# Normalised rows turned by a transposing transfer in the first stage of a hybrid encoder layer

**Trace summary.** The page is one execution under the profiler, slowest core; times in us unless marked ns, Lnnn a source line. Parts: engine busy times, 40 slices in busy tenths (PEclk is TensorE's granted clock), DMA queues, the critical chain, the costliest instruction groups (busy, mean ns, idle before and its releaser), DMA issues.

```text
span 3422.5 us, 61820 instructions; the slowest of 8 cores (3391.5 to 3422.5 us)
## 1 busy us (share of the span) xinstructions
PE 3029.7 (89%) x19672; PEld 1538.5 (45%) x19672; DVE 2097.2 (61%) x3726; ACT 1288.8 (38%) x2025; POOL 1472.5 (43%) x1817
## 2 busy tenths in 40 slices
PE   0999999998999865978899999999999999999778
PEld 0555544444444432444454545444454445445333
DVE  4377776676678581266565756556565656656563
ACT  2566555555555541123232333323232332323221
POOL 0245544345445332154363535535462544536441
PEclk9999999999999987989999999999999999999988
DMA  7554555476566535332746456373745546374444
GB/s 236 177 169 161 167 171 189 149 235 215 202 203 222 162 107 202 137 117 94 239 161 199 164 190 205 123 243 138 224 171 182 185 166 215 143 237 159 152 147 142
DMA packets 176555, 607.51 MB, mean 178 GB/s; under 512 B 39408, under 2 KB 53872, under 8 KB 148080
## 3 DMA queue, kind: packets, MB, share of 16 engines
q1 hardware_dynamic: 176240, 603.56, 53.0%
HBM read 479.11 MB, written 124.39 MB: 176 GB/s over the span
## 4 chain that ended last, share of the span: by engine, by line
PE 64%; DVE 13%; DMA 10%; issue 7%; ACT 3%; POOL 1%; SPq 1%; DVEq 1%; ACTq 0%; POOLq 0%
PE ps L693 60%; DMA xres<-x 6%; DVE ps L1188 4%; DVE Xr L1125 2%; PE ps L715 1%; DVE ps L1183 1%; PE ps L736 1%; DMA xtA<-w_feat 1%; ACT L937 1%; PE ps L904 1%; DVE hnA L1128 1%; SPq L596 1%; POOL S L1442 1%; DMA hnB<-hn_st 1%; DVE S L1125 1%
## 5 line engine op out<-in xcount | busy, mean ns | idle before, releaser
L693 PE MATMUL ps<-wr,hnB 128*128 128x512 bf16 (+1 forms) x4640 | 985.3, 368 | 48.9 <-DMA wr<-wb_mem 26.0
L693 PE MATMUL ps<-hnA,wfeat 128*128 128x512 bf16 x3584 | 833.6, 388 | 24.7 <-DVE hnA L1128 23.9
L693 PEld LDWEIGHTS ps<-wr,hnB 128*128 128x128 bf16 x4640 | 448.1, 99 | 516.2 <-issue 75.0
L693 PE MATMUL ps<-wr,oT 128*128 128x512 bf16 x2560 | 594.1, 388 | 0.5 <-DVE xres L1125 0.5
L693 PEld LDWEIGHTS ps<-hnA,wfeat 128*128 128x128 bf16 x3584 | 350.5, 100 | 435.6 <-issue 62.7
L1188 DVE SCALAR_TENSOR_TENSOR ps<-ur,convw_s,ps 128x512 f32<-128x512 bf16 x600 | 452.9, 755 | 63.7 <-DVE ps L1188 1.4
L1442 POOL TENSOR_TENSOR oall<-otm,zs 128x256 bf16<-128x256 f32 x160 | 108.0, 685 | 675.5 <-DVE otm L1125 510.4
L693 PEld LDWEIGHTS ps<-wr,oT 128*128 128x128 bf16 x2560 | 250.9, 100 | 305.2 <-issue 36.2
L1125 DVE TENSOR_TENSOR xres<-xres,ps 128x512 f32<-128x512 f32 x160 | 109.7, 685 | 337.2 <-DMA xres<-x 223.1
L1280 DVE SCALAR_TENSOR_TENSOR zs<-th,ps 128x512 bf16<-128x512 f32 x160 | 109.9, 687 | 299.0 <-ACT th L937 298.7
L1125 DVE TENSOR_TENSOR Xr<-dtB,cmat_b 128x512 bf16<-128x512 f32 x320 | 271.1, 887 | 0.0
(11 more groups left out here) (134 smaller groups left out, 4336.1 us busy)
## 6 DMA issues: line engine op xcount, KB each, us to landing
xin<-x SPq DMA_DIRECT2D x80, 1024.0 KB, 6.4
wr<-wb_z SPq DMA_DIRECT2D x40, 2048.0 KB, 7.8
wr<-wb_out SPq DMA_DIRECT2D x40, 2048.0 KB, 9.2
xres<-x SPq DMA_DIRECT2D x160, 256.0 KB, 5.9
y<-xres SPq DMA_DIRECT2D x160, 256.0 KB, 5.3
hn_st<-hnA SPq DMA_DIRECT2D x46, 512.0 KB, 8.0
hnB<-hn_st SPq DMA_DIRECT2D x46, 512.0 KB, 12.1
wr<-wb_q SPq DMA_DIRECT2D x10, 2048.0 KB, 8.6
```

The source lines that it names most:

```text
L693: return e.matmul(out, lhsT=lhsT, rhs=rhs, start=start, stop=stop, **kw)
```

**Starting point.**

| | before |
|---|---|
| time, median of 3 runs (lowest, highest) | 3639.93 us (3437.32, 3678.86) |
| the profiled execution's own time | 3424.23 us |
| its span, slowest core | 3422.5 us |
| busy over the span: TensorE, VectorE, ScalarE, GpSimd | 89%, 61%, 38%, 43% |
| busy from 900 to 1200 us: TensorE, VectorE, ScalarE, GpSimd | 273.95, 210.79, 171.55, 143.63 us |
| granted TensorE clock, 900 to 1200 us | 0.96 |
| DMA share, rate, 900 to 1200 us | 0.61, 196 GB/s |
| chain that ended last | TensorE 64%, VectorE 13%, DMA 10% |

**Computes.**

```python
def rms_norm(x, g):
    xf = x.astype(jnp.float32)
    y = xf * lax.rsqrt(jnp.mean(xf * xf, axis=-1, keepdims=True) + EPS)
    return (y * g.astype(jnp.float32)).astype(x.dtype)

def layer(x, mem, norm_g, w_in, ...):              # x: (4, 8192, 2048) and (4, 2048, 2048)
    hn = rms_norm(x, norm_g)
    proj = hn @ w_in
    xbc, z_ssd, dt_raw, q, k, v, z_att, mq, z_mem = split_cols(proj, IN_SIZES)
    xbc = jax.nn.silu(centred_dwconv(xbc, conv_w, conv_b))
    ...                                            # two SSD scans, windowed attention, memory attention
    return x + jnp.concatenate([o_ssd, o_att, o_mem], axis=-1) @ w_out
```

**Patch.** ScalarE's normalised rows `hn` are read by a transposing DMA that SyncE issues, in the step in which ScalarE writes them; it writes `hnA` directly. TensorE's 16 transposes and VectorE's two copies of a block go. The waits on VectorE's semaphore become waits on the transfer's (`d_ht`, one for each buffer of `hn`); the waits that kept `hnA` from being overwritten go from VectorE to SyncE.

```diff
@@ sync_program
-                    if kind == "nid" and n + 2 >= 4 and n + 2 < 4 * (NT + 1):
-                        load_x(n + 2)
+                    if kind == "nid":
+                        if n + 2 >= 4 and n + 2 < 4 * (NT + 1):
+                            load_x(n + 2)
+                        t_i, i = n // 4, n % 4
+                        if t_i >= 2:
+                            big.ready(sp, "u", t_i - 2, ta[t_i - 2]["ncb"] - 1)
+                            sml.ready(sp, "dt", t_i - 2)
+                            if i in ta[t_i - 2]["keep"]:
+                                sp.wait_ge(d_hst[n % 8], n - 8)
+                        sp.wait_ge(a_norm, "id", n)
+                        e.dma_start_transpose(out=hnA[:, t_i % 2, i], in_=hn[:, n % 2, :]).then_inc(d_ht[n % 2].up(n, by=16), 16)
...
-                                sp.wait_ge(v_norm, "ev", k)
+                                sp.wait_ge(d_ht[k % 2], k)
@@ tensor_program
                     for i in range(4):
-                        pe.wait_ge(v_norm, "ev", 4 * n + i)
+                        pe.wait_ge(d_ht[i % 2], 4 * n + i)
...
-                    if kind == "ntp":
-                        pe.wait_ge(a_norm, "id", n)
-                        for h in range(2):
-                            b = sml.take(pe, "nt", n, h)
-                            for k in range(8):
-                                c0 = (8 * h + k) * 128
-                                ins = e.transpose(out=pbf(b)[:, k * 128:(k + 1) * 128], in_=hn[:, n % 2, c0:c0 + 128], identity=identb)
-                            ins.then_inc(full[b].up(), 1)
@@ scalar_program
                         if n >= 2:
                             ac.wait_ge(p_norm, "t", n - 2)
-                            sml.ready(ac, "nt", n - 2, 1)
+                            ac.wait_ge(d_ht[n % 2], n - 2)
@@ vector_program
-            def norm_out(n):
-                t_i, i = n // 4, n % 4
-                for h in range(2):
-                    b = sml.ready(dv, "nt", n, h)
-                    if t_i >= 2 and h == 0:
-                        big.ready(dv, "u", t_i - 2, ta[t_i - 2]["ncb"] - 1)
-                        sml.ready(dv, "dt", t_i - 2)
-                        if i in ta[t_i - 2]["keep"]:
-                            dv.wait_ge(d_hst[n % 8], n - 8)
-                    copy(hnA[:, t_i % 2, i, 8 * h:8 * h + 8, :], pbf(b).rearrange("p (k n) -> p k n", n=128)).then_inc(
-                        v_norm.up("e" if h == 0 else "ev", n), 1)
-                    sml.done(v_norm, "nt", n, h)
...
                     if kind == "ntp":
-                        norm_out(n)
                         while wf < 12 and wf < 4 * (n + 1):
                             feat_w(wf)
                             wf += 1
```

More of the change, by code:

```diff
@@ L374, in build_once @@
         a_set, a_norm, a_u, a_cv, a_dt, a_sb = [sem(n) for n in ("a_set", "a_norm", "a_u", "a_cv", "a_dt", "a_sb")]
-        v_set, v_norm, v_conv, v_xt, v_dt, v_st = [sem(n) for n in ("v_set", "v_norm", "v_conv", "v_xt", "v_dt", "v_st")]
+        v_set, v_conv, v_xt, v_dt, v_st = [sem(n) for n in ("v_set", "v_conv", "v_xt", "v_dt", "v_st")]
         p_set, p_norm, p_halo, p_xw, p_prep = [sem(n) for n in ("p_set", "p_norm", "p_halo", "p_xw", "p_prep")]
@@ L384, in build_once @@
         d_hst = [sem(f"d_hst{i}") for i in range(8)]
+        d_ht = [sem(f"d_ht{i}") for i in range(2)]
         d_cst = [sem(f"d_cst{i}") for i in range(RC)]
@@ L400, in build_once @@
         nfence = {"act": 0, "dve": 0, "pool": 0, "sp": 0, "pe": 0}
-        ends = {"act": [a_set, a_norm, a_u, a_cv, a_dt, a_sb], "dve": [v_set, v_norm, v_conv, v_xt, v_dt, v_st],
+        ends = {"act": [a_set, a_norm, a_u, a_cv, a_dt, a_sb], "dve": [v_set, v_conv, v_xt, v_dt, v_st],
                 "pool": [p_set, p_norm, p_halo, p_xw, p_prep], "pe": full,
-                "sp": [d_const, d_wdt, *d_wf, *d_xin, *d_hst, *d_cst, *d_xst, *d_sst, *d_dst, *d_job, *d_jst]}
+                "sp": [d_const, d_wdt, *d_wf, *d_xin, *d_hst, *d_ht, *d_cst, *d_xst, *d_sst, *d_dst, *d_job, *d_jst]}
         def phase(eng, who):
@@ L708, in tensor_program @@
                     kind, n = st[0], st[1]
-                    if kind == "ntp":
-                        pe.wait_ge(a_norm, "id", n)
-                        for h in range(2):
-                            b = sml.take(pe, "nt", n, h)
-                            for k in range(8):
-                                c0 = (8 * h + k) * 128
-                                ins = e.transpose(out=pbf(b)[:, k * 128:(k + 1) * 128], in_=hn[:, n % 2, c0:c0 + 128], identity=identb)
-                            ins.then_inc(full[b].up(), 1)
-                    elif kind == "cvp":
+                    if kind == "cvp":
                         cb = st[2]
```

**Estimate beforehand.** The prediction took TensorE, mostly its dense matmuls, to bound the first stage. It summed -70 + 10 + 18 = -42 us against the profiled 3424 us, giving 3382 us, range 3320 to 3650.

**Effect.** The edit cost 2.2% of the run time.

The changed kernel takes 1.0222 times as long as the one before, 95% interval 1.0178 to 1.0266: 3513 us (3513.44 and 3513.75) where the kernel before takes 3437 us (3437.10 and 3437.32).

A forecast was written before the change was run, and what follows sets the result against it.

The forecast's parts named there:

- 70 of TensorE's 89 us: First stage: removing 16 transposes a block frees 89 us of TensorE over 84 blocks, 70 of them counted as gain.
- 10 us in all for tiles that begin late: First stage: 512 KB transfer per block on a queue at 60.5%, its landing delaying tiles; estimated cost 10 us in all.
- the start: Before the first dense matmul: first turning waits behind all feature-weight loads; first dense matmul at 104 us, 18 us later.
- The strongest way to the other side: First stage: turning cut into 256 B packets at 131 ns each, 25 us a block; about 4350 us, half price near 3600.

**Why the prediction was wrong.**

I forecast 3382 us, a gain of 42 us, as the sum of 70 us less for TensorE, 10 us more for tiles that begin late and 18 us more for a later start. The kernel became 76 us slower; at 3513 us it still lies in the range of 3320 to 3650 us, which held both a gain and a loss.

**The main cause.** A transfer per block between the normalising and the dense units costs stage one 106 us, more than the 75 us that TensorE and VectorE give back. With neither transposes nor transfers, stage one took 1072.4 us instead of 1147.6; with one plain transfer of 512 KB a block 1129.7 us; with the same bytes in packets of 256 B 1147.4 us; with the transposing transfer 1178.7 us. The late start (18 us) and a longer second stage (25 us) make up the rest.

**Right: 70 of TensorE's 89 us come back.** With the work gone and nothing in its place stage one is 75 us shorter and TensorE busy 78 us less. I read it off correctly from TensorE's 274 busy us of 300, with room for some waits that surface.

**Wrong: "10 us in all for tiles that begin late".** This is the step that failed; the term measured 106 us. What the traces show in its place, in medians over the cores, the changed kernel against the one with nothing in the transposes' place:
- The item itself was mis-sized. TensorE waits for the blocks of a tile to land 58 us in all, for 7 with nothing moved. Plain transfers of whole rows, which land after 7.5 to 8.4 us in the median and need no long issue, already make it 36 us.
- TensorE's waits for the convolutions' results grow from 57 to 72 us. My sum had no term for what the transfers do to the other engines. In the changed kernel ScalarE waits 52 us (core 3, 130 to 1160 us) for GpSimd's reciprocal root (31 with nothing moved) and 42 us for the stores of its state (none). It is not the two buffers of `hn`: once the first tile is under way ScalarE waited 0.8 us for one to come free.
- TensorE's busy time grows by 27 us with the same matmuls, as its granted clock in stage one falls from 0.97 to 0.94: it spends 138 us at the lower of its two levels, 1.2 GHz, for 58. My sum had no term for the clock. The three make up 93 of the 106 us.

By what the transfer is made of, the 106 us are, to within 1 us: 57 for any transfer at all, a plain one of 512 KB; 19 for cutting the same bytes into 256 B, with the queue's share at 82% from 900 to 1200 us where whole rows gave 73%; and 31 for what is left, the issue above all. The issue holds SyncE's queue for 6.5 us where a plain one takes 0.47; SyncE stood waiting for its next order in 649 us of the stretch from 300 to 1150 us before and in 250 us of it after. I gave neither the packets nor the issue a price in the sum. That the 31 us are the issue's alone is argued, by subtraction, and not shown: packets of 256 B also took longer in the changed kernel, 24 to 29 ns each (mean of a core, 900 to 1200 us) for 19 to 20 in the plain pieces. That issues can do it is shown by the kernel with 16 plain issues a block: 10.5 us of queue a block, a queue share of 63%, and 1.103 times the time of the kernel before.

**Right: the start.** I had the first dense matmul at 104 us; it came at 102.5 (median), 17.7 us later than before. Issued between the weight loads the first tile's turnings brought it to 78.0 us, and the kernel to a ratio of 1.0106.

**Missed: the second stage.** I took unchanged code for unchanged time. It needs 25 us more in the changed kernel and 17 to 29 us more in its variants, also in the one that moves only eight blocks. What the traces show is that its packets of 2 KB, the rows of `x` and of `y`, take 111 to 122 ns each (mean of a core, 1450 to 3300 us, in the changed kernel and five of its variants) where the two profiles of before have 98 to 110, and VectorE waits longer for `x` (269 us on core 7 in the stretch from the stage's first matmul to the end, for 218 and 236 in the two profiles of before). Why the same transfers take longer stays open; where the buffers lie in memory in a shorter program was not tried.

**The strongest way to the other side** supposed packets of 256 B at 131 ns each, by which the DMA engines would set the pace and the kernel take 4350 us or, at half the price, 3600. The packets came, 2080 a block. Their price did not: (0.872 - 0.605) x 16 engines x 300 us over 41,107 more packets is 31 ns each, and the engines stayed short of full, at 87%. Cutting the same bytes into such packets cost 19 us.

Two statements of the Trainium skill bear on this. "Advanced Engine Details and Errata", section "X-Bar Transpose (TRN2)", says that transposing DMAs on trn2 are as fast as regular ones. The landing nearly agrees (9.6 us against 8.4 us for whole rows, from 900 to 1200 us); the issue does not, 6.5 us against 0.47, and what follows it on the queue leaves late. "DMA: Bandwidth & Descriptors", section "Latency and other measured facts", gives a transposing transfer with a non-contiguous middle dimension 261 GB/s, by which, as an estimate, 512 KB would take 2.0 us; no turning landed here in less than 4.3 us, and in the full part of the stage they took 9.6, on a queue that the rest of the program kept 60% busy already.

**What to carry to other kernels.**

Moving a reshaping step from a busy engine to a transfer removes busy time but inserts a landing and a queue's order between producer and consumer; price it for every tile that waits for it, with what the waits do to the other engines and to the clock. Look at how much of a block's period the issuing queue has left: at 14 us a block and 3 to 5 us of other issues, 6.5 us more had 18% of stage one's chain of waits, and half of it in the worst stretches of 100 us. Before building on a cheaper transfer, run the kernel with nothing in its place and with a plain one: the first gave 75 us in stage one and the second only 18, so that with these buffers and this queue a better way of turning by DMA could have saved at most those 18 us there. Deeper buffers, and another engine's queue for the turnings, were not tried.

**What was not expected of the hardware.**

- The issue of a transposing transfer of 512 KB isn't a fixed time: on core 7 5.0 us for the first two together, 5.5 us for each of the next two, 6.5 us in the median, up to 11.9 us, with the queue's share near 87%.
- Splitting a plain transfer into 16 doesn't divide its issue: 0.62 us each for 8 rows, 0.47 us for 128.
- TensorE's time at 1.2 GHz in stage one goes with its idle time from kernel to kernel: 58 and 65 us beside 79 and 74 us idle, 102 beside 117, 118 beside 128, 138 beside 154.
- A changed first stage altered the second: 2 KB packets some 10% longer in unchanged code, and 25 us with them. The cause is open.
